# Attention on eight cores: products of probabilities and values issued two key tiles at a time

## The chip, the cores and the metric

The kernel runs on the 8 cores of one Trainium2 chip. Each core computes its own 256 output frames and writes only those. The time is that of the slowest core on the device, in microseconds (us); the time before is the median of three runs.

## What is computed

One encoder block over 16 meta frames and 2048 frames of width 1024. Attention with a forgetting gate on 8 heads of 64 (half of the mixing width), trailing pooling means on the other half, an output projection, then a gated MLP with a short causal convolution, each with a root-mean-square norm ahead. The attention, which is what matters here, is:

```
s = einsum('bqhd,bkhd->bhqk', q, k) / sqrt(64)
decay = F[t] - F[s],  F = cumsum(log_sigmoid(f_logit))
p = softmax(where(key <= query, s + decay, -1e30))
o = einsum('bhqk,bkhd->bqhd', p, v)
```

## The kernel before

**Tiling.** A core owns two sets of 128 frames, 1024 frames apart, each with a halo of 2 frames: 2 x 130 = 260 query columns (QN). Keys are cut into 17 tiles (NS): tile 0 with the 16 meta frames, tiles 1 to 16 with 128 frames each. Scores are held with keys on the partitions and queries on the columns. As attention is causal, a key tile meets only the queries that may see it: tiles 0 to 7 all 260 columns, tile 8 258, tiles 9 to 15 130, tile 16 128 (`first_query`, L189). Tiles 7, 8, 15 and 16 have an extra matmul that adds the mask of future keys (`mask_future`, L1326), 2 columns wide for tiles 7 and 15, 128 for tiles 8 and 16.

**Precision.** Scores come from two matmuls in the reduced fp32 format (L1395, L1396), with the key split into a high and a low part. The products of probabilities and values (`weigh`, L1399) are plain fp32: one matmul in the program, which the chip runs as two passes, so that the profile counts 272 of them at L1405 for 8 x 17 products. Their weights have 65 columns: 64 values and a column of ones that gives the softmax sums.

**The work on one head.** The softmax is shifted by a bound of the row maximum. For this the maxima of head h+1 are found while head h runs. For every key tile TensorE issues a coarse score of the next head (`maxima`, L1333, matmul at L1347) into one of three banks; VectorE folds it into a running maximum (L947, L950), in two alternating halves that are joined at the end (L955). Then TensorE transposes the result (`turn`, L1350, three fp32 transposes at L1357), VectorE reduces it (L960), TensorE spreads it (`spread`, L1360, L1366) and VectorE writes the shifts into the queries (L967, L969), for which the first score of the next head waits.

For every key tile of head h TensorE issues the scores (`scores`, L1382) into one of three score banks, and ScalarE takes the exponential (L718) into one of six buffers of probabilities (PROBS). The score of tile s = 17h + n waits for the exponential of s - 3. The product of a tile waits for its exponential and adds to the head's output bank; it frees the buffer of probabilities. ScalarE also writes the high parts of the next heads' keys (L710) between the exponentials of a head's first tiles and behind its last one, copies the finished output of the head before (L727, L728) behind the exponential of n = 4, and rounds a few weights (L643) behind that of n = 14 in heads 1 to 4. GpSimd writes the low parts of the keys (L591), and SP copies keys from one half of the partitions to the other (L458).

**The order on TensorE** is written out by hand in the loop at L1475. For each head and key tile: the scores, at most one coarse score of the next head, at n = 11 the transposes and at n = 13 the spread, then the product of the key tile three back (SLAG = 3), then the second coarse score. The coarse scores stand at n = 1 to 9, one at n = 1 and two from n = 2 on; the last of them, at n = 9 behind the product, is that of key tile 0. In head 7 there are no maxima; sums are spread there at n = 1, 2 and 4 (L1379) and the pooling maps run at n = 4, 6, 8 and 10. The last three products of head 7 stand behind the loop (L1497), followed by the output projection (`mix`).

Of the kernel before, what the change touches and what calls it, by code (L numbers as in the profile page):

```python
# [132 lines left out]
def frames(t):  # L133
    return (0, META) if t == 0 else (META + (t - 1) * P, P)
# [19 lines left out]
SLAG = 3  # L154
PROBS = 6
NS = TILES
# [32 lines left out]
def first_query(n):  # L189

    key = frames(n)[0]
    for s in range(SETS):
        if key < first_frame(s) + QS:
            return s * QS + max(0, key - first_frame(s))
# [25 lines left out]
def encoder_block(nc, i_, out):  # L220
    with ExitStack() as ctx:
# [22 lines left out]
        def region(size, *layouts):  # L244
# [40 lines left out]
        slots = slots_k + slots_v + slots_own  # L285

        (own, raw_first), (_, wsum), V32, (h2, sq2, xg, up, cv) = region(
            TILES * HEADS * VD * 4,
            lambda at: (pair("own", [P, KT, UN], at),
# [581 lines left out]
        def _(dve):  # L871
# [91 lines left out]
            def shifts(h):  # L963

                _, hi, lo = head_rows(h)
                dve.wait_ge(spread_done, h + 1)
                nc.vector.tensor_copy(Q2[hi:hi + 1, h, :], turn_ps[hi:hi + 1, 0:QN]).then_inc(shift_done, 1)  # L967
                dve.wait_ge(shift_done, 2 * h + 1)
                nc.vector.tensor_tensor(Q2[lo:lo + 1, h, :], turn_ps[hi:hi + 1, 0:QN],  # L969
                                        Q2[hi:hi + 1, h, :].bitcast(F32), ALU.subtract).then_inc(shift_done, 1)  # L970
# [271 lines left out]
        def _(pe):  # L1242
# [83 lines left out]
            def mask_future(ps, n):  # L1326

                if masked(n):
                    c0, first, width = masked(n)
                    return nc.tensor.matmul(ps[:, c0:c0 + width], mask_r[:, :], ident_r[:, first:P], start=False,  # L1330
                                            stop=True, skip_group_check=True)

            def maxima(h, x):  # L1333
                n, c0 = MAX_ORDER[x], first_query(MAX_ORDER[x])
                m, k0 = NS * h + x, frames(n)[0]
                if x == 0 and h == 0:
                    pe.wait_ge(v_out, ALL_V)
                    pe.wait_ge(qhi_done, 4)
                    pe.wait_ge(consts_r, 2)

                    pe.wait_ge(gate_done, 6)
                chunk = [c for c, (a, b) in enumerate(CHUNKS) if a <= n < b][0]
                pe.wait_ge(khi_done, len(CHUNKS) * h + chunk + 1)
                if m >= 3:
                    pe.wait_ge(max_read, m - 2)
                ps = max_ps[m % 3]
                mm = nc.tensor.matmul(ps[:, c0:QN], K2[h % 2][:, k0:k0 + P], Q2[:, h, c0:QN], start=True, stop=True)  # L1347
                (mask_future(ps, n) or mm).then_inc(max_done, 1)

            def turn(h):  # L1350
                pe.wait_ge(run_done, h + 1)
                if h == 0:
                    pe.wait_ge(gate_done, 6)
                else:
                    pe.wait_ge(shift_done, 2 * h)
                for x, c0 in enumerate((0, P, QN - P)):
                    mm = nc.tensor.transpose(turn_ps[:, x * P:(x + 1) * P], run[h % 2][0][:, c0:c0 + P], ident[:, :])  # L1357
                mm.then_inc(turn_done, 1)

            def spread(h):  # L1360

                pe.wait_ge(top_done, h + 1)
                if h == 0:
                    pe.wait_ge(ones_set, 2)
                for x, (c0, first) in enumerate(((0, 0), (P, 0), (2 * P, P - REST))):
                    mm = nc.tensor.matmul(turn_ps[:, c0:c0 + P - first], top[:, x:x + 1].to_broadcast([P, P]),  # L1366
                                          minus_ident[:, first:P], start=x == 0, stop=True, skip_group_check=True)
                mm.then_inc(spread_done, 1)

            def spread_sums(p):  # L1370
                pe.wait_ge(recip_done, (RECIPS, RECIPS, 2 * RECIPS, 2 * RECIPS + 1)[p])
                pe.wait_ge(sums_set, 6)

                if p == 0:
                    pe.wait_ge(shift_done, 2 * HEADS)
                else:
                    pe.wait_ge(norm_done, p)
                rows = slice(64 * (p % 2), 64 * (p % 2) + 64)
                nc.tensor.matmul(turn_ps[:, 0:QN], halves[rows, p % 2, :], sums[rows, p // 2, :], start=True, stop=True) \  # L1379
                    .then_inc(sums_spread, 1)  # L1380

            def scores(h, n):  # L1382
                s, c0, k0 = NS * h + n, first_query(n), frames(n)[0]
                if n == 0:
                    pe.wait_ge(shift_done, 2 * (h + 1))
                    pe.wait_ge(klo_done, h + 1)
                    pe.wait_ge(kdup_done[h % 2], 16 * (h // 2 + 1))
                    pe.wait_ge(qlo_done, HEADS)
                if 1 <= s < 3:

                    pe.wait_ge(proj_out, PROJ_UNITS - 2 + s)
                if s >= 3:
                    pe.wait_ge(exp_done, s - 2)
                ps = score_ps[s % 3]
                nc.tensor.matmul(ps[:, c0:QN], K2[h % 2][:, k0:k0 + P], Q2[:, h, c0:QN], start=True, stop=False)  # L1395
                mm = nc.tensor.matmul(ps[:, c0:QN], K1[h % 2][:, k0:k0 + P], Q1[:, h, c0:QN], start=False, stop=True)  # L1396
                (mask_future(ps, n) or mm).then_inc(score_done, 1)

            def weigh(h, n):  # L1399

                s, c0 = NS * h + n, first_query(n)
                pe.wait_ge(exp_done, s + 1)
                if n == 0 and h >= 2:
                    pe.wait_ge(o_copied, 2 * (h - 1))
                nc.tensor.matmul(o_ps[h % 2][0:VD, c0:QN], V32[:, n, h, :], prob[s % PROBS][:, c0:QN], start=n == 0,  # L1405
                                 stop=True, skip_group_check=True).then_inc(pv_done, 1)

            def map_pool(g):
                i = AT["pool", 0]
                pe.wait_ge(*lo_sem(i))  # L1410
                pe.wait_ge(dlo_done, g + 1)
                if g >= 2:
                    pe.wait_ge(map_read, g - 1)
                w, _ = weights(i)
                split_products(map_ps[g % 2][:, 0:QN], w, 0, lambda b, k: dd.part(b)[:, k, :], [g]) \
                    .then_inc(map_done, 1)
# [57 lines left out]
                keys(BLOCKS - 1, m, between)  # L1474
            for h in range(HEADS):  # L1475
                for n in range(NS):
                    scores(h, n)
                    if h + 1 < HEADS:
                        for x in MAX_HALVES[2 * n]:
                            maxima(h + 1, x)  # L1480
                        if n == TURN_AT:
                            turn(h + 1)
                        if n == SPREAD_AT:
                            spread(h + 1)
                    else:
                        if n in NORM_TILE:
                            spread_sums(NORM_TILE[n])
                        if n in (4, 6, 8, 10):
                            map_pool((n - 4) // 2)
                    if n >= SLAG:  # L1490
                        weigh(h, n - SLAG)
                    elif h:
                        weigh(h - 1, NS + n - SLAG)
                    if h + 1 < HEADS:
                        for x in MAX_HALVES[2 * n + 1]:
                            maxima(h + 1, x)
# [146 lines left out]
```

## Time and profile before

| what | us |
| --- | --- |
| three timed runs | 572.70, 574.43, 574.76 |
| their median | 574.43 |
| the profiled execution | 573.65 |
| its span on the slowest core | 571.8 |
| spans of the eight cores | 569.1 to 571.8 |
| TensorE busy in the span | 545.1 |
| VectorE, ScalarE, GpSimd busy | 374.2, 283.7, 109.5 |

The span runs from the first to the last instruction of the slowest core; the execution's own time is 1.85 us longer. Busy times of different engines overlap, and matmuls overlap one another, so a busy TensorE is not one at its peak. All rows below are of this one execution.

### The profile page before, as it was taken

The page shows a single profiled execution, that of the slowest core. Times are in us where ns is not written, and L with a number is a line of the kernel's source. Part 1 is how long each engine was busy: PE and PEld are TensorE (multiplying, and loading weights), DVE is VectorE, ACT ScalarE, POOL GpSimd, SP SyncE. Part 2 cuts the span into 40 slices and gives each one's busy share as a digit, 9 for nine tenths or more (in the row PEclk, how much of TensorE's full clock was granted, in tenths as well). Part 3 has the DMA queues.
Part 4 walks back from the last instruction along what each step waited for, and adds up shares of the span by engine and source line. Part 5 has one row for each costly group of instructions (what it writes and reads, how often), then busy time and mean ns, then how long its engine had stood idle before and what let it go on. Part 6 is the DMA issues. An engine that isn't in the chain of part 4 may idle for free.

```text
span 571.8 us, 10543 instructions; the slowest of 8 cores (569.1 to 571.8 us)
## 1 busy us (share of the span) xinstructions
PE 545.1 (95%) x4120; PEld 516.7 (90%) x4120; DVE 374.2 (65%) x700; ACT 283.7 (50%) x544; POOL 109.5 (19%) x84
## 2 busy tenths in 40 slices
PE   1989999999999999999999999998999999999995
PEld 1979999999999999988888888998999999999994
DVE  3888734324323634766666765679999988988973
ACT  6644543251341656167777668465455344344313
POOL 1030753330302312336454330000000000000000
PEclk9989999999999999999999999999999999999998
DMA  8945112102022001111221151656556665565501
GB/s 226 313 131 164 35 43 75 56 20 75 1 75 76 19 1 37 38 38 39 75 75 39 38 172 45 192 185 190 194 182 214 191 194 175 186 187 178 175 1 73
DMA packets 24016, 63.22 MB, mean 111 GB/s; under 512 B 1824, under 2 KB 11168, under 8 KB 23328
## 3 DMA queue, kind: packets, MB, share of 16 engines
q1 hardware_dynamic: 23968, 62.55, 35.9%
q8 instruction: 33, 0.54, 0.4%
q14 instruction: 15, 0.12, 0.1%
HBM read 57.27 MB, written 1.05 MB: 102 GB/s over the span
## 4 chain that ended last, share of the span: by engine, by line
PE 81%; DVE 8%; ACT 4%; DMA 4%; issue 2%; SPq 0%; DVEq 0%; ACTq 0%
PE bank L1247 35%; PE bank L1319 17%; PE bank L1531 10%; PE bank L1405 8%; PE bank L1347 3%; PE bank L1395 3%; PE bank L1396 2%; DMA x_raw<-in_x 2%; DMA own_raw<-in_x_own 2%; DVE slot_k_lo L876 1%; DVE xT_lo L890 1%; PE bank L1366 1%; DVE slot_v_lo L876 1%; ACT xg_hi L823 1%; DVE slot_own_lo L876 1%
## 5 line engine op out<-in xcount | busy, mean ns | idle before, releaser
L1319 PE MATMUL bank<-WV_hi,xT_hi 128*128 128x260 f32 x272 | 78.2, 288 | 0.0
L1319 PE MATMUL bank<-WV_hi,xT_lo 128*128 128x260 f32 x272 | 77.0, 283 | 0.0
L1319 PE MATMUL bank<-WV_lo,xT_hi 128*128 128x260 f32 x272 | 76.8, 282 | 0.0
L718 ACT ACTIVATE prob<-bank,gate 128x260 f32<-128x260 f32 (+3 forms) x136 | 55.3, 425 | 39.0 <-PE bank L1396 33.2
L1247 PE MATMUL bank<-xT_hi,WK_hi 128*128 128x256 f32 (+1 forms) x256 | 73.1, 286 | 0.1
L1247 PE MATMUL bank<-xT_lo,WK_hi 128*128 128x256 f32 (+1 forms) x256 | 72.3, 282 | 0.0
L1247 PE MATMUL bank<-xT_hi,WK_lo 128*128 128x256 f32 (+1 forms) x256 | 72.0, 281 | 0.0
L1405 PE MATMUL bank<-prob,V 128*65 128x260 f32 (+3 forms) x272 | 68.0, 333 | 0.0
L519 POOL TENSOR_TENSOR x_sq<-x_sq 128x1024 f32<-128x1024 f32 (+5 forms) x24 | 36.4, 1517 | 122.2 <-ACT x_sq L649 121.0
L1319 PEld LDWEIGHTS bank<-WV_hi,xT_hi 128*128 128x128 f32 x272 | 51.2, 188 | 0.2
L1319 PEld LDWEIGHTS bank<-WV_lo,xT_hi 128*128 128x128 f32 x272 | 51.2, 188 | 0.2
L1319 PEld LDWEIGHTS bank<-WV_hi,xT_lo 128*128 128x128 f32 x272 | 51.2, 188 | 0.0
L1247 PE MATMUL bank<-xg_hi,slot_k_hi 128*128 128x260 f32 x176 | 50.0, 284 | 0.0
L1247 PE MATMUL bank<-xg_lo,slot_k_hi 128*128 128x260 f32 x176 | 49.9, 283 | 0.0
L1247 PE MATMUL bank<-xg_hi,slot_k_lo 128*128 128x260 f32 x176 | 49.8, 283 | 0.0
L1247 PEld LDWEIGHTS bank<-xT_hi,WK_hi 128*128 128x128 f32 x256 | 48.1, 188 | 0.5 <-issue 0.3
L1247 PEld LDWEIGHTS bank<-xT_hi,WK_lo 128*128 128x128 f32 x256 | 48.4, 189 | 0.0
L1247 PEld LDWEIGHTS bank<-xT_lo,WK_hi 128*128 128x128 f32 x256 | 48.2, 188 | 0.0
L935 DVE TENSOR_TENSOR K<-bank,rstd 128x256 f32<-128x256 f32 (+1 forms) x32 | 13.6, 424 | 51.7 <-PE bank L1247 51.4
L1247 PE MATMUL bank<-xg_hi,slot_v_hi 128*128 128x260 f32 x160 | 45.3, 283 | 1.6 <-DVE up L1171 1.6
L1347 PE MATMUL bank<-Q,K 128*128 128x260 f32 (+3 forms) x136 | 46.1, 342 | 0.3 <-ACT K L710 0.2
L1395 PE MATMUL bank<-Q,K 128*128 128x260 f32 (+3 forms) x136 | 45.9, 338 | 0.2 <-DVE Q L969 0.2
(206 smaller groups left out, 1536.3 us busy)
## 6 DMA issues: line engine op xcount, KB each, us to landing
raw_late<-in_w_gate SPq DMA_DIRECT2D x21, 512.0 KB, 3.4
raw_late<-in_w_value SPq DMA_DIRECT2D x21, 512.0 KB, 3.7
raw_late<-in_w_down SPq DMA_DIRECT2D x21, 512.0 KB, 3.5
x_raw<-in_xb SPq DMA_DIRECT2D x7, 1024.0 KB, 6.0
K<-K SPq DMA_DIRECT2D x8, 516.0 KB, 4.2
raw_late<-in_w_out SPq DMA_DIRECT2D x5, 512.0 KB, 6.6
raw_first<-in_w_v SPq DMA_DIRECT2D x3, 520.0 KB, 4.2
raw_first<-in_w_q SPq DMA_DIRECT2D x3, 512.0 KB, 11.0
```

Source lines behind the costliest of these rows:

```text
L519: nc.gpsimd.tensor_tensor(x_sq[:, 0:half, 0:n], x_sq[:, 0:half, 0:n], x_sq[:, half:2 * half, 0:n], ALU.add).then_inc(add_done, 1)
L718: nc.scalar.activation(prob[s % PROBS][:, c0:QN], score_ps[s % 3][:, c0:QN], ACT.Exp, scale=SCALE, bias=gate[:, n, h:h + 1]).then_inc(exp_ ...
L823: nc.scalar.activation(xg.hi[:, m, :], h2[:, m, :], ACT.Copy, scale=const("g2", m)).then_inc(xg_hi, 1)
L876: nc.vector.tensor_tensor(w.lo[:, part], raw[raw_slot(i)][:, 0:width(i)], w.hi[:, part].bitcast(F32), ALU.subtract).then_inc(w_lo_dve, 1)
L935: nc.vector.tensor_tensor(K32[:, m, pos], proj_ps[u % 2][:, 0:n], rstd[:, ring], ALU.mult) \
L1247: mm = nc.tensor.matmul(dst, w.part(a)[:, w0 + k * P:w0 + (k + 1) * P], moving(b, k), start=first and x == 0 and y == 0, stop=last and x = ...
L1319: mm = nc.tensor.matmul(v_ps[v % 4][:, 0:VH], xT.part(a)[:, k, f0:f0 + P], WV.part(c)[:, w0:w0 + VH], start=k == 0 and y == 0, stop=k == K ...
L1347: mm = nc.tensor.matmul(ps[:, c0:QN], K2[h % 2][:, k0:k0 + P], Q2[:, h, c0:QN], start=True, stop=True)
L1395: nc.tensor.matmul(ps[:, c0:QN], K2[h % 2][:, k0:k0 + P], Q2[:, h, c0:QN], start=True, stop=False)
L1396: mm = nc.tensor.matmul(ps[:, c0:QN], K1[h % 2][:, k0:k0 + P], Q1[:, h, c0:QN], start=False, stop=True)
L1405: nc.tensor.matmul(o_ps[h % 2][0:VD, c0:QN], V32[:, n, h, :], prob[s % PROBS][:, c0:QN], start=n == 0, stop=True, skip_group_check=True).t ...
L1531: mm = nc.tensor.matmul(y_ps[2 * s + c][:, :], hid[j % 2].part(a)[:, s * P:(s + 1) * P], w.part(b)[:, half(c)], start=False, stop=j == FT ...
```

## The change

At an even score tile number s = 17h + n no product is issued any more. At an odd s two are issued, those of the key tiles numbered s - 4 and s - 3, in that order and across the border of a head where need be. They stand where the one product stood. The products behind the loop stay as they were.

```diff
             for h in range(HEADS):
                 for n in range(NS):
+                    s = NS * h + n
                     scores(h, n)
...
-                    if n >= SLAG:
-                        weigh(h, n - SLAG)
-                    elif h:
-                        weigh(h - 1, NS + n - SLAG)
+                    if s % 2:
+                        for t in (s - SLAG - 1, s - SLAG):
+                            if t >= 0:
+                                weigh(t // NS, t % NS)
                     if h + 1 < HEADS:
                         for x in MAX_HALVES[2 * n + 1]:
                             maxima(h + 1, x)
```

## Rows read from the trace of the kernel before

**Rows 1.** The page: its span, and the chain that ended last by engine.
```profile
span 571.8 us, 10543 instructions; the slowest of 8 cores (569.1 to 571.8 us)
...
PE 81%; DVE 8%; ACT 4%; DMA 4%; issue 2%; SPq 0%; DVEq 0%; ACTq 0%
```

**Rows 2.** Busy us by stretch, instructions, clock, DMA: head 4; then all eight heads.
```profile
core 0: us, PE busy (x) PEld busy (x) DVE busy (x) ACT busy (x) POOL busy (x), PEclk, DMA share, GB/s
...
297.70:312.00 14.30, 13.84 (x104) 12.05 (x103) 9.65 (x24) 10.94 (x25) 7.03 (x2) 1.00 0.18 39
...
sum 112.20, PE 109.50 PEld 95.60 DVE 71.37 ACT 80.74 POOL 45.07; mean PE 13.69 PEld 11.95 DVE 8.92 ACT 10.09 POOL 5.63
```

**Rows 3.** Waits in attention, 241 to 354 us: who <- whom: us, times, longest.
```profile
ACT prob L718 <- PE bank L1396: 33.2, 42, 9.8
...
PEld bank L1395 <- ACT prob L718: 1.7, 8, 0.2
...
PEld bank L1347 <- ACT K L710: 1.5, 5, 0.4
```

**Rows 4.** Chain of waits, head 3, n = 6 to 10: start, us, what.
```profile
288.09 0.12 PE bank L1347
...
288.77 0.17 PE bank L1395
...
291.60 0.17 PE bank L1395
291.77 0.11 PE bank L1396
...
292.11 0.44 PE bank L1405 x2
292.54 0.13 PE bank L1347
...
292.70 0.50 DVE run_first L950
```

**Rows 5.** Chain of waits, head 3, n = 12 to 15.
```profile
294.86 0.22 PE bank L1405 x2
295.08 0.06 PE bank L1395
295.15 0.11 PE bank L1396
...
296.77 0.28 PE bank L1405 x2
```

**Rows 6.** Chain of waits, the last four products of head 7.
```profile
353.01 0.89 PE bank L1405 x8
```

**Rows 7.** Chain of waits, head 4, from the last maximum to the transposes.
```profile
306.86 0.13 PE bank L1347
...
307.01 0.50 DVE run_second L950
...
307.53 0.44 DVE run_second L955
...
308.02 0.55 PE bank L1357 x3
```

**Rows 8.** Timeline of ScalarE (n = 14, head 3) and VectorE (tiles 15, 16, head 4).
```profile
296.36 0.37 ACT L718 ACTIVATE prob<-bank,gate 128x130 f32<-128x130 f32 x1 [0.69 <-PE bank L1396]
296.62 1.05 ACT L643 ACTIVATE slot_k_hi<-raw 128x1024 fp32r<-128x1024 f32 x1
...
305.95 0.35 DVE L950 SCALAR_TENSOR_TENSOR run_second<-bank,gate,run_second 128x130 f32<-128x130 f32 x1 [0.20 <-PE bank L1330]
306.45 0.35 DVE L950 SCALAR_TENSOR_TENSOR run_second<-bank,gate,run_second 128x128 f32<-128x128 f32 x1
```

**Rows 9.** Timeline of TensorE, head 3: a maximum ahead of a product and one behind.
```profile
285.99 0.28 PE L1347 MATMUL bank<-Q,K 128*128 128x260 f32 x1
...
286.36 0.47 PE L1347 MATMUL bank<-Q,K 128*128 128x260 f32 x1
```

## The prediction

> **What bounds the kernel now.** I read the page first: of a span of 571.8 us the chain that ended last lies 81% on TensorE [rows 1]. The profiled execution took 573.65 us, and the three timed ones had a median of 574.43. The change touches only the eight heads of attention, from 241.7 to 353.9 us. The busy time by stretch shows TensorE occupied in 13.84 of the 14.30 us of head 4, and 109.50 of 112.20 us over the eight, at a granted clock of 1.00 [rows 2]. VectorE (71 us) and ScalarE (81 us) have room on the average. The waits then say who waits for whom: ScalarE's exponentials wait 33.2 us for scores, while TensorE's weight loads wait for ScalarE only 1.7 us (score tiles) and 1.5 us (the first maxima of a head) [rows 3]. So TensorE sets the pace, with short stops in each head.
>
> The last view is the chain of waits cut to one head. Where it runs on TensorE, each piece is how far TensorE's end moved on with that piece: the true price of a matmul where it stands. A matmul's own duration is no price, as matmuls overlap.
>
> What the pieces show:
> - A product of one key tile is two passes: 0.44 us for 260 columns [rows 4], 0.22 for 130 [rows 5].
> - A 260-column score or maximum costs 0.12 behind another of 260 columns [rows 4].
> - A 130-column one costs 0.06 right behind a product (L1395), but 0.11 behind a short matmul (L1396) [rows 5]. Behind a short one a 260-column one costs 0.17 instead of 0.12 [rows 4].
>
> I read the difference of 0.05 as the part of a 128-column weight load that a 130-column matmul is too short to cover; a product is long enough to cover it. **So today each product, wherever it stands between two short matmuls, hides one gap of 0.05 us.** A second product behind it hides nothing more: the eight passes at the end take 0.89 us, 0.111 each [rows 6], which is what two passes cost in a lone product, 0.22.
>
> **The change part by part.** No instruction, operand or DMA is added or removed, and the order on TensorE is written out by hand, so it does what it says. Number the score tiles s = 17h + n. At even s the product (key tile s-3, an odd number) now stands aside until s+1, from s = 4 to 134: 66 products, each one tile later. Odd s issues two. As 17 is odd, in heads 0, 2, 4, 6 the steps without a product are the even n, in heads 1, 3, 5, 7 the odd n.
>
> *Load gaps.* A step left without a product loses 0.05 where the matmul ahead of the gap is short. For n up to 4 (head 7: up to 5) it has 260 columns: nothing. In the even heads the short ones are n = 6, 8, 10, 12, 14, 16 (24 in all); in heads 1, 3, 5 n = 5, 7, 9, 13, 15 (15; at n = 11 the transposes stand there, 128 fp32 columns, as long as a load); in head 7 n = 7, 9, 11, 13, 15 (5). With a two-column mask ahead the product itself costs 0.28 instead of 0.22 [rows 5], and a score directly behind such a mask 0.17 [rows 4] instead of 0.06, so the loss is again 0.05. That makes 44 gaps, 2.2 us. Some fall into time in which TensorE waits anyway: n = 10 of the even heads and n = 9 of 1, 3, 5 (the wait for the transposes), n = 14 and 16 ahead of heads 1, 3, 5 and n = 15 of those heads (the wait for ScalarE at the next head's start): 16. Left: 28 x 0.05 = **1.4 us**.
>
> *The wait for the transposes, even heads.* The last maximum (key tile 0, at n = 9) is followed on VectorE by 0.50 and 0.44 us, then by the transposes (L1357) that start the next head's row maxima. From that maximum's end at 306.99 to the transposes' end at 308.57 there are 1.57 us; TensorE's own work in it is two score tiles (0.17 each), one 260-column product (0.44) and 0.33 for the transposes, so it waits 0.46 [rows 7]. After the change the product at n = 10 is gone from there. As many products as before precede the last maximum, so VectorE and the transposes come at the same time; TensorE only waits 0.44 longer, and the product, key tile 7, has to run behind the transposes. Four heads: **+1.76 us**.
>
> *Odd heads.* Here the pair at n = 10 stands inside this wait and the product at n = 9 no longer stands ahead of the last maximum. TensorE passes from the mask of key tile 16 to the last maximum in 0.17 instead of 0.44 + 0.13 [rows 4]. VectorE then has to finish tile 16 first (0.35) [rows 8], so it starts on tile 0 about 0.41 behind that mask instead of 0.59: **-0.18** a head. TensorE's work up to the transposes is then 0.17 + 0.17 + 0.88 + 0.17 = 1.39 us against VectorE's 0.41 + 0.50 + 0.44 and some 0.06 between, 1.41, so it does not become the bound. Two more shifts cancel: the product of the previous head's key tile 15 now runs behind this head's first maximum (+0.22), and the score at n = 14 has one 130-column product fewer ahead (-0.22). That score starts ScalarE's weight copy and key copies, for which the next head's first maximum waits [rows 3]; ScalarE is idle 0.69 just ahead of it [rows 8], so the gain is passed on. Three heads: **-0.54 us**.
>
> *Costed at nothing.* Later products free the probability buffers later, but with six buffers a product is still out two score tiles before its buffer is wanted; without that cover each exponential would hold the third score bank and with it TensorE. The copy of a finished head (L727) needs key tile 16's product, now at n = 3 at the latest, and stands behind the exponential of n = 4. The moved product's own waits (its exponential; in head h its bank) are no later than those of the score ahead of it in the queue. POOL and SP wait for none of the moved instructions; SP's load of x_own waits for the last score, which has one product fewer ahead, so it comes no later than the rest.
>
> **Sum:** 1.4 + 1.76 - 0.54 = +2.6 us, passed on whole, since the projections and the MLP hang on the last product. Against the profiled execution this gives 576.25. That one lay 0.8 under the median; from the middle of the four executions shown, 574.0, it is **576.7 us**, +0.46%. A measurement of this kernel can tell about 0.5% (2.9 us) from no change, so the likeliest case sits just under it.
>
> **The bound on the one unseen form.** Back-to-back products of 260 columns from different key tiles do not occur before. Nearest are the two passes of one such product (0.44 together) and the 130-column run at the end [rows 6]: both say no gap and no gain. Had a pass behind another product a gap of 0.05, 66 pairs would add 3.3 us; had it a gain, it could only come from streaming under 0.22 a pass, for which no row speaks.
>
> **Rivals.**
> *A, faster: a price for changing between fp32 and the reduced format, of which the change saves half.* In the timeline the matmul right behind a product lasts 0.47 us, its like elsewhere 0.28 [rows 9]. If that were time, 66 avoided changes would save 12.5 us: 564 with the losses above left out. It decides from 0.085 us a change on (2.6 + 2.9 us over 66). Against it: the chain moves on only 0.06 and 0.12 behind a product, not more than elsewhere [rows 4, 5]. Chance 0.05.
>
> *B, no gaps: the weight load is paid in full wherever it stands.* Then only the waits count: 1.76 - 0.54 = +1.2, 575.2, no change. For it: the gaps are read from ends, not seen by themselves. Against: the 0.06 behind a product and 0.11 behind a score are the same shape twice in each tile [rows 5]. Chance 0.15. The Trainium skill ("TensorE: Matmul & The Clock Gate", "What overlaps and what doesn't") says that a weight load overlaps running matmuls only where it goes to another group of rows; all loads here take the same rows, so by that rule this case would hold. The trace disagrees: a 260-column matmul costs 0.12 with its load [rows 4], which is just twice the 0.06 of 130 columns without a load in the way [rows 5].
>
> *C, clearly slower: two products in a row keep the maxima from VectorE.* In heads with 260-column pairs TensorE gives no maximum for 0.88 us, VectorE empties its three banks, and comes late to the last maximum; the transposes would then come up to 0.44 later in each of seven heads: +3.1 on top, 579.8. It decides from the point where VectorE has no idle time ahead of key tile 16. Against: it idles 0.20 just ahead of tile 15 [rows 8]. Chance 0.10.
>
> **How the numbers follow.** The forecast has 0.70. Its own spread (gaps of 0.04 to 0.06, odd heads gaining nothing to 0.3, executions 2 us apart) is 575.2 to 578.2. Taking in B and the lower half of C, the range is 574.2 to 578.9. Of the forecast's 0.70 about 0.27 lies above 0.5%, which with C makes slower 0.37; the rest with B makes the same 0.58; faster is A, 0.05.
>
> **What would show it.** In the chain of waits after: products in runs of 0.88 and 0.44; scores directly behind scores at 0.11; transposes of heads 0, 2, 4, 6 with a wait near 0.9 and those of 1, 3, 5 near 0.25; even heads longer by about 0.6 and odd ones unchanged within 0.1; the last product near 356.5 us. It would be wrong if runs of products moved on by more or less than 0.22 and 0.44 each, if scores behind scores went at 0.06, or if the waits at the transposes did not part by heads.

## The result, and the profile after

The changed kernel is slower: a median of 578.47 us against 574.60 for the kernel before, six runs each, and a ratio of 1.0079 (95% interval 1.0060 to 1.0099). By that ratio it is about +4.5 us, where +2.6 had been forecast: the sign and the order of size were right, the size too small. The time lies inside the range, but what the prediction held likeliest, a time that can't be told from no change (0.58), did not come; the interval lies wholly above 1.

Where the time went is plain from one measure, used throughout below: the **stretch**, from the start of the first score (L1395) to the end of the last product (L1405) on one core. Before, its median over the eight cores is 111.71 us (111.70 to 111.79), after 115.96 (115.91 to 115.99). These +4.25 us are the loss; the parts ahead of it (241 us) and behind it (218 us) differ by 0.5 us at most on the median core. (The expectations below say "end of the first score"; all stretches were taken from its start.) Of one experiment, that of the late maximum, only cores 4 to 7 are used, whose granted clock was 0.99 to 1.00, while cores 0 to 3 were at 0.88 to 0.91. Chains and timelines of the changed kernel and of the late maximum are those of core 5, all others those of core 0.

The page of the profile after: span and shares of the chain that ended last.

```profile
span 578.1 us, 10543 instructions; the slowest of 8 cores (572.8 to 578.1 us)
...
PE 81%; DVE 7%; DMA 5%; ACT 5%; issue 2%; SPq 0%; DVEq 0%; ACTq 0%
```

The number of instructions is the same, and the shares are within a point of those before [rows 1]; TensorE's path still sets the time, and the stretch says that the loss lies in the attention. The chain of waits cut to head 4 (its columns: start, us, what) shows it in order:

```profile
301.88 0.30 PE bank L1347
302.18 0.23 PE bank L1405 x2
...
303.05 0.49 ACT prob L718
303.54 0.04 issue
303.58 0.39 PE bank L1395
...
304.27 0.88 PE bank L1405 x4
...
309.08 0.14 PE bank L1347
...
309.24 0.50 DVE run_second L950
...
310.25 0.55 PE bank L1357 x3
310.79 0.87 PE bank L1405 x4
311.66 0.06 PE bank L1395
311.73 0.11 PE bank L1396
311.84 0.11 PE bank L1395
311.94 0.11 PE bank L1396
```

Read from below. The last two pairs are scores: the first behind two products costs 0.06 + 0.11, the next, behind a score, 0.11 + 0.11. That is the load gap of 0.05. Two products of 260 columns take 0.88, twice the 0.44 of one [rows 4]: a second one neither gains nor loses. From the last maximum's end (309.22) to the transposes' end (310.80) there are 1.58 us, as before [rows 7], but TensorE's own work in it is now only 0.17 + 0.22 + 0.33 = 0.72, so it waits 0.86 instead of 0.46, and the product of key tile 7 stands behind. Two places at the top were not forecast. Before, they read (core 0):

```profile
300.24 0.12 PE bank L1347
300.35 0.44 PE bank L1405 x2
...
301.83 0.28 PE bank L1395
...
302.91 0.36 PE bank L1395
```

A maximum of n = 3 takes 0.30 instead of 0.12 (300.24). The score of n = 5 starts only when an exponential is done (303.54); TensorE's end, at 303.44 behind the mask ahead of it, moves on by 0.53 there, before by 0.28 (301.83). In both cases the products (302.18, 304.27) come after the stop, not before it.

In head 5 the same view reads:

```profile
317.83 0.29 PE bank L1347
318.12 0.88 PE bank L1405 x4
319.00 0.12 PE bank L1347
...
319.12 0.23 PE bank L1395
...
323.47 0.11 PE bank L1330
323.58 0.17 PE bank L1347
...
323.93 0.88 PE bank L1405 x4
...
324.98 0.46 PE bank L1357 x3
```

Here the stop is at n = 4 (0.29 for a maximum). On the other side the last maximum follows its mask after 0.17, two products stand inside the wait for the transposes, and from that mask's end (323.58) to the transposes' end 1.86 us pass; before, in head 3, it was 2.15, from 292.11 [rows 4] to 294.26:

```profile
293.71 0.55 PE bank L1357 x3
```

How far the changed kernel is behind at the end of the first score matmul (L1395) of n = 14 of each head, counted from the start of the stretch (medians over the eight cores), sums this up:

| head | 0 | 1 | 2 | 3 | 4 | 5 | 6 | 7 | last product |
| --- | --- | --- | --- | --- | --- | --- | --- | --- | --- |
| us behind | 0.86 | 0.92 | 1.79 | 1.86 | 2.71 | 2.79 | 3.68 | 3.98 | 4.25 |

Each of heads 0, 2, 4 and 6 adds 0.85 to 0.89, each of heads 1, 3 and 5 0.06 to 0.08. The forecast was 0.6 and nothing within 0.1.

### The profile page after: what moved, and what is told of

The parts are those of the page before. It is cut to its first block, busy times and chain, and to the rows that moved or that the text cites. A ratio compares the mean times of both kernels' runs of the same rounds, so it can differ in the third digit from the quotient of the medians.

```text
span 578.1 us, 10543 instructions; the slowest of 8 cores (572.8 to 578.1 us)
## 1 busy us (share of the span) xinstructions
PE 548.6 (95%) x4120; PEld 519.5 (90%) x4120; DVE 371.8 (64%) x700; ACT 282.6 (49%) x544; POOL 109.6 (19%) x84
## 4 chain that ended last, share of the span: by engine, by line
PE 81%; DVE 7%; DMA 5%; ACT 5%; issue 2%; SPq 0%; DVEq 0%; ACTq 0%
PE bank L1247 36%; PE bank L1319 17%; PE bank L1532 10%; PE bank L1405 7%; PE bank L1347 3%; PE bank L1395 3%; PE bank L1396 2%; DMA own_raw<-in_x_own 2%; DMA x_raw<-in_x 2%; DMA raw_late<-in_w_value 2%; DVE xT_lo L890 1%; PE bank L1366 1%; DVE slot_k_lo L876 1%; DVE slot_v_lo L876 1%; DVE slot_own_lo L876 1%
## 5 line engine op out<-in xcount | busy, mean ns | idle before, releaser
L718 ACT ACTIVATE prob<-bank,gate 128x260 f32<-128x260 f32 (+3 forms) x136 | 54.0, 424 | 44.3 <-PE bank L1396 36.8
L1405 PE MATMUL bank<-prob,V 128*65 128x260 f32 (+3 forms) x272 | 56.9, 332 | 0.0
L1247 PE MATMUL bank<-xg_lo,slot_v_hi 128*128 128x260 f32 x160 | 46.1, 288 | 0.0
L1247 PE MATMUL bank<-xg_hi,slot_v_lo 128*128 128x260 f32 x160 | 46.1, 288 | 0.0
```

Of the source, the lines that this page charges most:

```text
L718: nc.scalar.activation(prob[s % PROBS][:, c0:QN], score_ps[s % 3][:, c0:QN], ACT.Exp, scale=SCALE, bias=gate[:, n, h:h + 1]).then_inc(exp_ ...
L1247: mm = nc.tensor.matmul(dst, w.part(a)[:, w0 + k * P:w0 + (k + 1) * P], moving(b, k), start=first and x == 0 and y == 0, stop=last and x = ...
```

## The experiments

Nine kernels were run. In most a counter `weighed` goes through the products in order, and a condition says at which steps those up to s - 3 are issued; what is left over follows behind the loop:

```diff
+            weighed = 0
...
-                    if n >= SLAG:
-                        weigh(h, n - SLAG)
-                    elif h:
-                        weigh(h - 1, NS + n - SLAG)
+                    if CONDITION:
+                        while weighed <= s - SLAG:
+                            weigh(weighed // NS, weighed % NS)
+                            weighed += 1
```

| experiment | stretch, us | against before | ratio of times (95% interval) |
| --- | --- | --- | --- |
| before | 111.71 | | |
| the change | 115.96 | +4.25 | 1.0079 (1.0060 to 1.0099) |
| four products moved | 113.48 | +1.77 | 1.0041 (1.0021 to 1.0061) |
| even n everywhere | 112.78 | +1.07 | 1.0025 (1.0010 to 1.0040) |
| odd n everywhere | 117.92 | +6.21 | 1.0118 (1.0074 to 1.0162) |
| products ahead of the transposes | 114.33 | +2.62 | 1.0034 (1.0018 to 1.0049) |
| gaps in the last head | 111.99 | +0.28 | 1.0005 (0.9991 to 1.0019) |
| change for n above 5 | 112.94 | +1.23 | 1.0026 (1.0013 to 1.0039) |
| change for n up to 5 | 114.01 | +2.30 | 1.0041 (1.0026 to 1.0057) |
| the change with a late maximum | 116.15 to 116.20 (cores 4 to 7) | +4.44 to +4.49 | none |
| two products moved per head | 108.90 | -2.81 | 0.9951 (0.9937 to 0.9965) |

The theory under test was that the loss is made of waits that products used to fill, which go by the parity of the head, beside small load gaps. Its rival was a price for each pair or gap, wherever it stands.

**Four products moved.**

```diff
+                    if not (n == 10 and h % 2 == 0):
```

> Four products alone are moved: in heads 0, 2, 4, 6 the one of n = 10 goes behind the transposes, to n = 11; all else as before. Measured by the stretch from the end of the first score to the end of the last product of attention (111.7 us before, 115.95 with the change). If the wait for the transposes is what these four cost, each loses its 0.44 us: stretch 113.4 (113.2 to 113.6), waits at those transposes near 0.9 us. If the change costs a price per parted or paired product (4.25 us over 66, 0.064 each), the stretch is 111.95.

Measured: 113.48. Four products moved by one tile cost 1.77 us, 0.44 each, in line with 4 x 0.44 and far from the rival's 111.95. Counted as in the table by heads, each of heads 0, 2, 4 and 6 is 0.43 to 0.44 longer and the others are as long as before. In the chain of waits (head 4) two products stand behind the transposes, and the order is otherwise as before:

```profile
308.78 0.13 PE bank L1347
...
309.94 0.55 PE bank L1357 x3
310.49 0.87 PE bank L1405 x4
```

**Even n everywhere, odd n everywhere.**

```diff
+                    if n % 2 == 0:
```

> Products two at a time at the even n of every head (n = 0 takes one), so that every head has the order that the change gives to heads 1, 3, 5. 64 products are paired and 40 load gaps opened, about as many as with the change. If the cost lies in waits that products no longer fill, by the parity of the head: those heads cost 0.06 to 0.15 us from first maximum to first maximum, so the stretch is 112.3 to 113.2 us. If it lies in the pairs or the gaps themselves (4.25 us over 44 gaps, 0.097 each), 115.6.

```diff
+                    if n % 2 == 1:
```

> Products at the odd n of every head (n = 1 takes three), so that every head has the order that the change gives to heads 0, 2, 4, 6; about as many gaps (45). If waits by parity are the cost: 0.85 us a head over seven heads and 0.3 in the last, stretch 117.5 to 118.5 us. If pairs or gaps are the cost: 116.0.

Measured: 112.78 and 117.92. Both kernels issue nearly all products in pairs and have about as many gaps (40 and 45), and they differ by 5.1 us. A price per pair or gap cannot do that; where a product stands decides.

**The change with the products of n = 11 ahead of the transposes.**

```diff
                         if n == TURN_AT:
+                            if s % 2:
+                                for t in (s - SLAG - 1, s - SLAG):
+                                    weigh(t // NS, t % NS)
                             turn(h + 1)
...
-                    if s % 2:
+                    if s % 2 and (n != TURN_AT or h + 1 == HEADS):
```

> The change, with the products of n = 11 put ahead of the transposes instead of behind them. This touches heads 0, 2, 4, 6 alone. If TensorE's wait for the transposes is lost time there, two products (0.87 us) fill it: less 0.87 in each of four heads, part of which (up to 0.25) comes back as a wait at the spread of the maxima: stretch 113.0 (112.5 to 113.6). If the cost is in the gaps, which stay, the stretch stays at 115.95.

Measured: 114.33, outside the expected 112.5 to 113.6. The wait for the transposes is gone, but half of it comes back one step later, where up to 0.25 had been allowed for. In the chain of head 4:

```profile
308.19 0.88 PE bank L1405 x4
309.07 0.34 PE bank L1357 x3
...
309.43 0.57 DVE fe L960
310.00 0.04 issue
310.04 0.83 PE bank L1366 x6
```

The transposes take their own 0.34 right behind the products. Then VectorE's reduction (L960) is late: the spread (L1366) starts when it is done, 0.47 us later than the two score tiles ahead of it allow. Of the 0.87 that the products fill, 0.41 a head is won. That half of a filled wait returns as the next wait is the plainest sign that this stretch is a chain through VectorE with TensorE's products as filling.

**Load gaps by themselves.**

```diff
+                    if not (h == HEADS - 1 and n in (7, 9, 11, 13, 15)):
```

> The order of before; only in head 7, which has no maxima and no wait behind n = 4, the products of n = 7, 9, 11, 13, 15 go one tile later. This measures the load gap by itself. If a score behind a short matmul pays 0.05 for its weights: five gaps, stretch 111.95 us against 111.70. If the loads are paid in full wherever they stand: 111.70, no change.

Measured: 111.99, five gaps for 0.28 us, 0.057 each; too little for the timed runs to tell, but not for the stretch. The chain of waits in the last head shows scores at 0.06 + 0.11 behind products and at 0.11 + 0.11 behind scores:

```profile
351.82 0.06 PE bank L1395
351.88 0.11 PE bank L1396
352.00 0.11 PE bank L1395
352.11 0.11 PE bank L1396
```

So a weight load is covered by a running product and not by a 130-column score. The rule of the Trainium skill ("TensorE: Matmul & The Clock Gate", "What overlaps and what doesn't") that loads overlap only on other groups of rows would have given 111.71; the measurement decides against it here.

**The change for n above 5 alone, and for n up to 5 alone.**

```diff
+                    if n <= 5 or s % 2:
```

> The change for n above 5, single products as before for n up to 5. 41 of its 44 gaps stay, and the four longer waits for the transposes. If 1.2 us and more of the change's cost are waits at a head's start (the maxima for their three banks, the scores for the exponentials) that products no longer fill, the stretch falls to between 113.0 and 114.4 us. If the cost sits in the gaps or in the later tiles, it stays at 115.5 to 115.8.

```diff
+                    if n > 5 or s % 2:
```

> The counterpart: the change for n up to 5 alone, single products as before from n = 6 on. There are three gaps (0.15 us) and nothing moves near the transposes. If the waits at a head's start are a cost of their own, the stretch is 113.0 to 113.9 us. If not, 111.85.

Measured: 112.94 (just under the expected 113.0 to 114.4) and 114.01 (just over 113.0 to 113.9). Moving products at a head's start alone, where there are hardly any gaps, costs 2.30 us; all the rest of the change costs 1.23. By heads, counted as in the table, the moves up to n = 5 alone cost 0.25 or 0.26 in heads 0, 2, 4 and 6, then 0.13, 0.49 and 0.45 in heads 1, 3 and 5, and 0.23 in head 7. The two halves sum to 3.53 of 4.25, so they are not quite independent. The difference lies in head 1: there the halves alone come to -0.75 and +0.13, the change to +0.06, while in every other head they add up to the change within 0.04. Why head 1 differs was not tried. The chain of the kernel with moves up to n = 5 shows both stops of the changed kernel in head 4:

```profile
298.51 0.32 PE bank L1347
...
299.69 0.49 ACT prob L718
...
300.23 0.39 PE bank L1395
```

**The late maximum.** Here the stopped maximum of n = 3 (heads 1, 3, 5: n = 4) stands behind its step's products.

```diff
-                        for x in MAX_HALVES[2 * n]:
-                            maxima(h + 1, x)
+                        if n != 3 + h % 2:
+                            for x in MAX_HALVES[2 * n]:
+                                maxima(h + 1, x)
...
-                        for x in MAX_HALVES[2 * n + 1]:
+                        for x in (MAX_HALVES[2 * n] if n == 3 + h % 2 else []) + MAX_HALVES[2 * n + 1]:
                             maxima(h + 1, x)
```

> The change, but the first maximum of n = 3 in heads 0, 2, 4, 6 and of n = 4 in heads 1, 3, 5 stands behind that step's two products instead of ahead of them. With the change TensorE stops 0.15 to 0.2 us ahead of that maximum. If it stops there because VectorE has not yet read one of the three banks, the stop is gone: heads 1, 3, 5 win 0.15 to 0.2 each; in the other heads the exponential that the score of n = 5 waits for takes the stop over (0.30 there becomes up to 0.48). Stretch 115.3 to 115.6 us against 115.95. If the stop is a fixed cost of maxima close together, the stretch stays at 115.95.

Measured on cores 4 to 7: 116.15 to 116.20, no gain but 0.2 more, outside both expectations. The stop at n = 3 and 4 is gone, but in the even heads a larger one (0.43) appears at the second maximum of n = 4, and in heads 1, 3 and 5, which were to win, one at the second maximum of n = 5: these heads are 0.05 to 0.09 longer than with the change. The timeline of TensorE in head 4 names what ended the stop:

```profile
300.87 0.28 PE L1347 MATMUL bank<-Q,K 128*128 128x260 f32 x1
301.34 0.36 PE L1347 MATMUL bank<-Q,K 128*128 128x260 f32 x1 [0.19 <-DVE run_second L950]
```

Three maxima in a row have filled the banks, and the next waits until VectorE has read one. The stop only moves; the run does not show a way to save it. In the changed kernel itself the same bank is seen at n = 3. First VectorE, then TensorE's weight loads, in head 4:

```profile
301.19 0.88 DVE L947 TENSOR_SCALAR run_second<-bank,gate 128x260 f32<-128x260 f32 x2 [2.37 <-PE bank L1347]
...
301.48 0.19 PEld L1396 LDWEIGHTS bank<-Q,K 128*128 128x128 f32 x1
301.79 0.19 PEld L1347 LDWEIGHTS bank<-Q,K 128*128 128x128 f32 x1
```

Of the two readings that the first row merges, the one of the maximum three back ends at 301.68. TensorE's queue leaves its wait for that bank (L1345) at 301.72, and the load of the stopped maximum starts at 301.79, 0.31 behind the load ahead of it instead of the usual 0.12. In heads 1 to 6, on cores 0 and 5, this load starts 0.11 to 0.12 us behind the end of that reading every time. So the stop is the wait for the bank.

**Two products moved per head.** The parts of the change that won, without the rest: in heads 0 to 6 the product of n = 9 goes into the wait for the transposes, and that of n = 13 behind the score of n = 14.

```diff
+                    if not (h + 1 < HEADS and n in (9, 13)):
```

> The order of before with two products moved in each of heads 0 to 6: that of n = 9 to n = 10, into the wait for the transposes, and that of n = 13 to n = 14, behind the score there. If what the change gained in heads 1, 3, 5 is real and separable from its losses, each head gains 0.30 us at the transposes, and heads 1 to 4 0.17 more at the score of n = 14: stretch 109.0 us (108.6 to 109.6), time 0.4 to 0.55% under before. If every product that leaves its place costs a gap or a price, with no gain, 112.4.

Measured: stretch 108.90, time 571.74 us, a ratio of 0.9951 (0.9937 to 0.9965). This beats both kernels. In the chain of head 4 the two products stand ahead of the transposes, which now cost 0.46:

```profile
305.62 0.11 PE bank L1330
305.74 0.17 PE bank L1347
...
306.08 0.88 PE bank L1405 x4
...
307.12 0.46 PE bank L1357 x3
```

From that mask's end (305.73) to the transposes' end (307.58) there are 1.85 us. Before, it was 2.15: the mask ended one product (0.44) ahead of 306.86, and the transposes at 308.57 [rows 7]. The product has left the path ahead of the maximum and fills the wait behind it: 0.30 a head, 2.1 us in seven heads. The other 0.7 us belong to the product of n = 13 by difference; it was not moved alone.

## Why the prediction fell short

**Right.** TensorE's path bounds these heads, and a product is cover for whatever stands beside it. The load gap was put at 0.05 and measures 0.057. Products back to back move on by 0.22 and 0.44, so the bound on the unseen form held. In the even heads each loses 0.44 at the transposes; four products moved alone cost 1.77 us, against 1.76. Rival A, a price for changing the format, has nothing to show: behind a pair the next matmul costs the same 0.06 and 0.12 as behind one product. Rival B fell with the five gaps.

**Too small in the forecast: the gain of the odd heads.** Taken as 0.18 at the transposes; from 2.15 to 1.86 it is 0.29, and with two products moved in every head 0.30. VectorE's finish of tile 16 held it up less than reckoned: in head 5 it starts on tile 0 0.31 us behind the mask, not 0.41. TensorE's wait at these transposes is then 0.13 (0.46 less its own 0.33), where near 0.25 had been named.

**The step that failed** is the head's start, of which the prediction said "For n up to 4 (head 7: up to 5) it has 260 columns: nothing", and whose other waits stood under "Costed at nothing" with the words that the moved product's own waits "are no later than those of the score ahead of it". That is true of the product and not the point. What matters is the maxima and scores that now come earlier because the product is no longer ahead of them. At n = 3 (odd heads n = 4) the maximum comes to banks that are still full, at n = 5 the score comes to an exponential that is still running; TensorE stops, and the product that would have filled the stop is issued behind it. Before, the product ran in the meantime: head 4 then lost 0.05 at n = 5 (0.28, where the same place without a stop takes 0.23 in head 5) and 0.19 at n = 6 (0.36 instead of 0.17), now 0.18 at n = 3 and 0.30 at n = 5. The moves up to n = 5 by themselves cost 2.30 us. For them the forecast held 0.22 in each of three heads and three gaps, 0.81 in all, so some 1.5 us were missing; the whole miss is 4.25 - 2.6 = 1.65.

By heads: the even ones were forecast at 0.6 and cost 0.86, four times 0.26 missing, which is what the moves at their start cost alone. From the score of n = 14 in head 6 to the end seven gaps (0.35) were forecast and 0.57 measured; of the rest, 0.17 is the second spread of sums (L1379) of head 7, which waits that much longer for VectorE. In heads 3 and 5 the extra loss at the start (about 0.2) and the extra gain at the transposes (0.11) half cancel, so that they look nearly as forecast by luck; head 1 comes to the same sum, but its parts do not add up.

**Rival C** had the right pair of engines and the wrong direction. It asked whether two products in a row starve VectorE. It is the step without a product, three maxima in a row, that overfills VectorE's banks and stops TensorE. No lateness of the transposes came from it beyond what is counted above.

Left open: why the two halves of the change, which sum to 0.7 less than the 4.25 us, do not add up in head 1.

## What to carry to other kernels

Work that fills a wait has no price of its own; its price is the wait it fills. Before moving it, list for every step what the engine would run into without it: a bank not yet read, a result not yet there, a weight load not yet covered, and look one wait further, as a filled wait may come back as the next one. Moving the same filler by one tile cost 0.44 us at one step and won 0.30 at another, so try single moves before a regular pattern: two moves a head were worth 2.81 us, the pattern as a whole lost 4.25.

## What the runs showed of the hardware that was not expected

The pace of ScalarE at a head's start differs by head though the instructions have the same shapes. In the timeline of ScalarE of the kernel before, first in head 4, then in head 5:

```profile
298.88 0.48 ACT L718 ACTIVATE prob<-bank,gate 128x260 f32<-128x260 f32 x1
299.38 0.63 ACT L710 ACTIVATE K<-K 64x512 fp32r<-64x512 f32 x1
300.04 0.48 ACT L718 ACTIVATE prob<-bank,gate 128x260 f32<-128x260 f32 x1
...
312.91 0.47 ACT L718 ACTIVATE prob<-bank,gate 128x260 f32<-128x260 f32 x1
313.27 0.63 ACT L710 ACTIVATE K<-K 64x512 fp32r<-64x512 f32 x1
313.79 0.48 ACT L718 ACTIVATE prob<-bank,gate 128x260 f32<-128x260 f32 x1
```

An exponential and a key copy take 1.16 us from start to start in head 4 and 0.88 in head 5, where each starts 0.11 before the one ahead has ended. In heads 0, 2, 4, 6 the copy writes partitions 64 to 127, in 1, 3, 5 partitions 0 to 63. Whether that is the cause was not tried. In the kernel before, stops of scores for exponentials at n = 4 to 6 are seen in heads 0, 2, 4 and 6 alone, which goes with it.
